# A new order for the first blocks of the input projection, and shared roots after them

### What is the reference?

```python
h = rmsnorm(x, norm_g) @ w_in
qa, ka, va, za, qb, kb, vb, zb, ga, gb = jnp.split(h, _split_points(), axis=-1)
qa = rmsnorm(qa.reshape(B, T, H_A, 2, DK_A), qn_g)
ka = rmsnorm(ka.reshape(B, T, H_A, 2, DK_A), kn_g)
va = va.reshape(B, T, H_A, DV_A)
```

### Which lines change?

The first four blocks take q of all, then k of all, then v of all, and each of these products is followed at once by its own root. Norms and transposes of blocks 2 to 5 are placed between them. From block 4 on, q and k are multiplied one after the other and share one Ln and one Exp over 16 columns; the factor of 1/8 that q's root had moves into q's gain. The q and k transposes become two steps, qtr and ktr, which both use bank 6; bank 7 joins the banks of the products. Eight blocks of x are asked for at the start (four of them in memory that the retention weights take later); the retention tables and the state are asked for after block 12's norm.

```diff
     def bank(self, kind):
         n = self.nbank[kind]
         self.nbank[kind] += 1
-        return 2 + n % 4 if kind == "p" else 6 + n % 2
+        return (2, 3, 4, 5, 7)[n % 5] if kind == "p" else 6 + n % 2
 
     def projections(self):
+        def project(b, what):
+            self.add("proj", b, what, self.bank("p"))
+            if what != "v":
+                self.add("roots", b, what, self.proj_bank(b, "q"), self.proj_bank(b, "k"))
...
+        for b in range(2):
+            self.add("norm", b)
+        for b in range(2):
+            turned(b)
+        project(0, "q")
+        project(1, "q")
+        for b in (2, 3):
+            self.add("norm", b)
+            turned(b)
+            project(b, "q")
+            self.add("qtr", b - 2)
+        self.add("norm", 4)
+        turned(4)
         for b in range(4):
-            self.add("norm", b)
-        for b in range(3):
-            self.add("xtr", b, b % 2)
-        for b in range(3):
+            project(b, "k")
+            if b < 2:
+                self.add("qtr", b + 2)
+            if b:
+                self.add("ktr", b - 1)
+        self.add("norm", 5)
+        turned(5)
+        for b in range(4):
+            project(b, "v")
+            if b == 1:
+                self.add("ktr", 3)
+        self.add("norm", 6)
+        for b in range(4, 17):
             self.add("proj", b, "q", self.bank("p"))
-        self.add("xtr", 3, 1)
-        for b in range(3):
             self.add("proj", b, "k", self.bank("p"))
...
+            if b > 4:
+                self.add("qtr", b - 1)
+            rows(b, 3)
+            self.add("roots", b, "qk", self.proj_bank(b, "q"), self.proj_bank(b, "k"))
+            turned(b + 2)
+            if b > 4:
+                self.add("ktr", b - 1)
+            project(b, "v")
+        self.add("qtr", 16)
+        self.add("ktr", 16)
...
     xin = [ar.take(1024, F32) for _ in range(4)]
+    xin += [WB[:, 8192 + 2048 * i:10240 + 2048 * i].bitcast(F32) for i in range(4)]
...
-            take(7, "kT", b)
+
+        def ktr(b):
+            nt = blk_info(b)[1]
+            take(6, "kT", b)
             e.wait_ge(*at("knb", b))
...
+        def roots(b, what, bq, bkk):
+            nt = blk_info(b)[1]
+            own = root_cols[what]
+            e.wait_ge(*at("ss8", b, what[-1]))
+            e.activation(out=rs8[0:nt, b % 2, own], in_=ss8[0:nt, b % 2, own], func=AF.Ln, bias=epscol[0:nt, 0:1],
+                         scale=1.0 / 64).then_inc(up("rs8", "rs8_ln", b, what), 1)
+            e.wait_ge(*at("rs8_ln", b, what))
+            e.activation(out=rs8[0:nt, b % 2, own], in_=rs8[0:nt, b % 2, own], func=AF.Exp, scale=-0.5
+                         ).then_inc(up("rs8", "rs8", b, what), 1)
...
-        load_x(2)
-        load_x(3)
+        for b in range(2, 8):
+            load_x(b)
```

More of the change, by code:

```diff
@@ new lines, in rows, with turned @@
+        def rows(b, ahead):
+            if b + ahead <= 16:
+                self.add("norm", b + ahead)
+        def turned(b):
+            if b <= 16:
+                self.add("xtr", b, b % 2)
+        for b in range(2):
[9 more added lines that the diff above has]
+            self.add("qtr", b - 2)
@@ L182, in projections, with proj_bank @@
-        self.add("qktr", 16)
+            if b > 4:
[8 more added lines that the diff above has]
+        self.add("ktr", 16)
+    def proj_bank(self, b, what):
+        for s in self.steps:
+            if s[0:3] == ("proj", b, what):
+                return s[3]
@@ L561, in _write_program, with x_slot @@
     rsx = ar.take(18, F32)
-    ss8 = ar.take(32, F32).rearrange("p (n g) -> p n g", n=4)
-    rs8 = ar.take(32, F32).rearrange("p (n g) -> p n g", n=4)
+    ss8 = ar.take(32, F32).rearrange("p (n g) -> p n g", n=2)
+    rs8 = ar.take(32, F32).rearrange("p (n g) -> p n g", n=2)
+    def x_slot(b):
+        return xin[b if b < 8 else b % 4]
     ar, ar2 = Area(WA[:, 0:8192]), Area(TMP)
@@ L645, in proj, with qtr @@
             ins.then_inc(up("proj_mm", what + "_mm", b), 1)
-        def qktr(b):
+        def qtr(b):
             nt = blk_info(b)[1]
@@ L654, in qktr @@
             ins.then_inc(up("qk_tr", "q_tr", b), 1)
-            take(7, "kT", b)
+        def ktr(b):
+            nt = blk_info(b)[1]
+            take(6, "kT", b)
             e.wait_ge(*at("knb", b))
             for h in range(4):
-                ins = e.transpose(out=banks_bf[7][:, h * 128:h * 128 + nt], in_=knb[b % 3][0:nt, h * 128:(h + 1) * 128],
+                ins = e.transpose(out=banks_bf[6][:, h * 128:h * 128 + nt], in_=knb[b % 3][0:nt, h * 128:(h + 1) * 128],
                                   identity=ident[0:nt, 0:nt])
@@ L880, in out @@
                 ins.then_inc(up("y_mm", "y_mm", b, half), 1)
-        do = {"xtr": xtr, "proj": proj, "qktr": qktr, "scores": scores, "values": values, "ct": ct, "za": za, "rq": rq,
+        do = {"xtr": xtr, "proj": proj, "qtr": qtr, "ktr": ktr, "scores": scores, "values": values, "ct": ct, "za": za, "rq": rq,
               "rk": rk, "rv": rv, "rz": rz, "rt": rt, "rs": rs, "ru": ru, "ro": ro, "rb": rb, "oa": oa, "gate_in": gate_in, "gate": gate,
@@ L901, in slot @@
         return normed_order.index(u) % 2
+    sq_order = [(s[1], s[2]) for s in steps if s[0] == "proj" and s[2] != "v"]
+    root_cols = {"q": slice(0, 8), "k": slice(8, 16), "qk": slice(0, 16)}
     def scalar_program(e):
@@ L908, in norm @@
             e.wait_ge(*at("xin", b))
-            e.activation(out=xjunk[0:nt, :], in_=xin[b % 4][0:nt, :], func=AF.Square, accum_out=ssx[0:nt, b:b + 1]
+            e.activation(out=xjunk[0:nt, :], in_=x_slot(b)[0:nt, :], func=AF.Square, accum_out=ssx[0:nt, b:b + 1]
                          ).then_inc(up("x_sq", "x_sq", b), 1)
@@ L934, in proj, with ktr @@
             if n >= 2:
[L935 to L946, removed]
+                e.wait_ge(*at("ss8", *sq_order[n - 2]))
+            e.activation(out=sq[n % 2][0:nt, :], in_=banks[bk][0:nt, :], func=AF.Square).then_inc(up("sq", "sq", b, what), 1)
+        def roots(b, what, bq, bkk):
[7 more added lines that the diff above has]
+                         ).then_inc(up("rs8", "rs8", b, what), 1)
+        def ktr(b):
             nt = blk_info(b)[1]
@@ L951, in qktr @@
             dst = kT_s[:, :, :] if b == 0 else kT[:, :, (b - 1) * 128:b * 128]
-            src = banks_bf[7][:, 0:512].rearrange("p (h t) -> p h t", h=4)[:, :, 0:nt]
+            src = banks_bf[6][:, 0:512].rearrange("p (h t) -> p h t", h=4)[:, :, 0:nt]
             e.mul(out=dst, in_=src, mul=qkg[:, 1:2]).then_inc(up("kT", "kT", b), 1)
@@ L1041, in gate @@
                          scale=0.5).then_inc(up("gate", "tgb", fb, t), 1)
-        do = {"norm": norm, "proj": proj, "qktr": qktr, "scores": scores, "za": za, "rz": rz, "rq": rq, "rv": rv,
+        do = {"norm": norm, "proj": proj, "roots": roots, "ktr": ktr, "scores": scores, "za": za, "rz": rz, "rq": rq, "rv": rv,
               "ro": ro, "oa": oa, "gate": gate}
@@ L1056, in vector_program @@
         e.memset(epscol[:, 0:1], EPS)
-        e.memset(epscol[:, 1:2], 64 * EPS)
         e.memset(ssx, 0.0).then_inc(up("setup", "ssx"), 1)
@@ L1078, in norm @@
                 e.wait_ge(*at("x_tr", b - 3))
-            e.scalar_tensor_tensor(out=xnb[b % 3][0:nt, :], in0=xin[b % 4][0:nt, :], scalar=rsx[0:nt, b:b + 1],
+            e.scalar_tensor_tensor(out=xnb[b % 3][0:nt, :], in0=x_slot(b)[0:nt, :], scalar=rsx[0:nt, b:b + 1],
                                    in1=gbc[0:nt, :], op0=ALU.mult, op1=ALU.mult).then_inc(up("xnb", "xnb", b), 1)
@@ L1104, in proj, with roots, qtr @@
             state["sq"] += 1
[L1105 to L1122, removed]
+            e.wait_ge(*at("sq", b, what))
+            e.tensor_reduce(out=ss8[0:nt, b % 2, root_cols[what]], in_=sq[n % 2][0:nt, :].rearrange("p (g d) -> p g d", g=8),
+                            axis=AX.X, op=ALU.add).then_inc(up("ss8", "ss8", b, what), 1)
+        def roots(b, what, bq, bkk):
+            nt = blk_info(b)[1]
+            e.wait_ge(*at("rs8", b, what))
+            for one in what:
+                scale = rs8[0:nt, b % 2, root_cols[one]].unsqueeze(2).to_broadcast([nt, 8, 64])
+                src = banks[bq if one == "q" else bkk][0:nt, :].rearrange("p (g d) -> p g d", g=8)
+                if one == "q":
+                    if b >= 3:
+                        e.wait_ge(*at("q_tr", b - 3))
+                    e.tensor_tensor(out=qnb[b % 3][0:nt, :].rearrange("p (g d) -> p g d", g=8), in0=src, in1=scale,
+                                    op=ALU.mult).then_inc(up("qn", "qn", b), 1)
+                else:
+                    if b:
+                        e.wait_ge(*at("kob", b - 1))
+                    e.tensor_tensor(out=knf[0:nt, :].rearrange("p (g d) -> p g d", g=8), in0=src, in1=scale, op=ALU.mult
+                                    ).then_inc(up("knf", "knf", b), 1)
+        def qtr(b):
             nt = blk_info(b)[1]
@@ L1125, in qktr @@
                 e.wait_ge(*at("consts"))
```

(42 more changed lines are left out.)

### What did one profiled run look like?

One profiled execution on the slowest core, in us unless ns is written; L12 is line 12 of the kernel. 1 busy time (PEld: TensorE's weight loads), 2 busy tenths in 40 slices (PEclk: granted clock), 3 DMA queues, 4 the chain that ended last, 5 costly groups with the idle time before them and its releaser, 6 DMA issues.

```text
span 870.9 us, 17380 instructions; the slowest of 8 cores (865.2 to 870.9 us)
## 1 busy us (share of the span) xinstructions
PE 724.2 (83%) x5366; PEld 400.5 (46%) x5366; DVE 353.0 (41%) x984; ACT 394.0 (45%) x762; POOL 273.8 (31%) x779
## 2 busy tenths in 40 slices
PE   0678888889888787898887868878799999999996
PEld 0234444345454444555454435444344444566643
DVE  2446666314344343544454354344422223322232
ACT  2345565466565556566465645644332220233300
POOL 1125444504262523425161134322622220122200
PEclk9989999999999999899799998989999999999999
DMA  8836886364040404404040030000593007400047
GB/s 185 208 105 139 215 184 147 96 75 59 5 50 1 50 3 49 49 2 50 1 50 1 2 56 1 2 1 1 117 166 70 0 1 242 134 1 2 1 121 254
DMA packets 42121, 63.03 MB, mean 72 GB/s; under 512 B 20144, under 2 KB 26416, under 8 KB 40624
## 3 DMA queue, kind: packets, MB, share of 16 engines
q0 software_dynamic: 24432, 25.33, 21.2%
q1 hardware_dynamic: 17600, 36.60, 13.1%
HBM read 69.29 MB, written 17.83 MB: 100 GB/s over the span
## 4 chain that ended last, share of the span: by engine, by line
PE 46%; issue 15%; DVE 11%; POOL 11%; ACT 9%; DMA 5%; POOLq 1%; DVEq 1%; SPq 0%; ACTq 0%
PE psall L622 10%; PE psall L867 7%; PE psall L852 6%; PE psall L846 6%; PE psall L878 4%; PE psall L717 4%; DMA KVQ<-x_p 3%; DVE OAB L1106 2%; PE psall L676 2%; DMA OAB<-x_p 2%; POOL smalls L1451 2%; POOL smalls L1445 2%; POOL smalls L1443 2%; POOL smalls L1447 2%; ACT TMP L909 2%
## 5 line engine op out<-in xcount | busy, mean ns | idle before, releaser
L965 ACT ACTIVATE TMP<-psall,btab 128x768 bf16<-128x768 f32 (+2 forms) x204 | 163.9, 829 | 93.8 <-PE psall L676 53.8
L622 PE MATMUL psall<-WB,XNT 128*128 128x512 bf16 (+1 forms) x408 | 103.8, 400 | 13.0 <-DVE TMP L1183 7.2
L717 PE MATMUL psall<-KVQ,TMP 128*128 128x129 bf16 x1088 | 98.4, 225 | 17.7 <-ACT TMP L965 16.6
L643 PE MATMUL psall<-WA,XNT 128*128 128x512 bf16 (+1 forms) x408 | 97.3, 391 | 0.0
L1341 DVE SCALAR_TENSOR_TENSOR TMP<-TMP,psall 128x512 f32<-128x512 f32 (+2 forms) x80 | 47.2, 594 | 118.5 <-PE psall L867 67.8
L717 PEld LDWEIGHTS psall<-KVQ,TMP 128*128 128x128 bf16 x1088 | 71.3, 99 | 47.3 <-issue 38.5
L1535 POOL TENSOR_TENSOR KVQ<-TMP 128x512 bf16<-128x512 f32 (+2 forms) x40 | 43.1, 1078 | 153.1 <-DVE TMP L1341 153.1
L1035 ACT ACTIVATE TMP<-psall,smalls 128x512 f32<-128x512 f32 (+2 forms) x40 | 24.5, 614 | 112.6 <-PE psall L846 112.6
L676 PE MATMUL psall<-KVQ 64*128 64x384 bf16 (+2 forms) x408 | 67.0, 325 | 0.0
L622 PEld LDWEIGHTS psall<-WB,XNT 128*128 128x128 bf16 (+1 forms) x408 | 38.5, 102 | 58.3 <-issue 24.8
L878 PE MATMUL psall<-WA,KVQ 128*128 128x512 bf16 (+1 forms) x272 | 60.8, 386 | 2.5 <-POOL KVQ L1535 2.5
(11 more groups left out here) (150 smaller groups left out, 1173.9 us busy)
## 6 DMA issues: line engine op xcount, KB each, us to landing
OAB<-x_p SPq DMA_DIRECT2D x16, 512.0 KB, 8.2
KVQ<-x_p SPq DMA_DIRECT2D x16, 512.0 KB, 5.3
WB<-w_in POOLq DMA_DIRECT2D x7, 1024.0 KB, 13.6
y_p<-KVQ SPq DMA_DIRECT2D x24, 256.0 KB, 3.4
k_p<-TMP SPq DMA_DIRECT2D x16, 256.0 KB, 2.6
v_p<-TMP SPq DMA_DIRECT2D x16, 256.0 KB, 3.2
WA<-ck POOLq DMA_DIRECT2D x8, 512.0 KB, 7.9
WA<-cv POOLq DMA_DIRECT2D x32, 128.0 KB, 7.7
```

Of the source, the lines that this page charges most:

```text
L622: ins = e.matmul(banks[bk][0:nt, :], lhsT=XNT[:, kc_, c0:c0 + nt], rhs=Wt[:, kc_, :], start=(kc_ == 0), stop=(kc_ == 7))
L643: ins = e.matmul(banks[bk][0:nt, :], lhsT=XNT[:, c, c0:c0 + nt], rhs=Wt[:, c, :], start=(c == 0), stop=(c == 7))
L717: ins = e.matmul(banks[4 + c][:, qi * 129:(qi + 1) * 129], lhsT=p[:, c * 384 + qi * 128:c * 384 + (qi + 1) * 128], rhs=V[:, j - 1, h, 0:12 ...
L965: ins = e.activation(out=p[:, 0:768].rearrange("p (c n) -> p c n", c=2)[:, :, c0:nq], in_=two[:, :, c0:nq], func=AF.Exp, bias=btab[:, col: ...
```

### What were the times without the change?

| what | value |
|---|---|
| median of 3 runs | 874.54 us (872.03 to 920.47) |
| profiled execution | 872.65 us |
| span of the slowest core in it | 870.9 us |
| TensorE busy | 724.2 us (83%) |
| ScalarE busy | 394.0 us (45%) |
| VectorE busy | 353.0 us (41%) |
| GpSimd busy | 273.8 us (31%) |

### Faster or slower?

Run time went up by 3.1%.

The changed kernel took 900.22 us (median; 899.65 to 902.37) against 874.71 us; the ratio to the kernel before is 1.0307, with an interval of 1.0276 to 1.0338: slower by about 27 us. In some executions of any of these kernels one die is granted a lower clock and the time is some per cent longer (920.47 us once for the kernel before); medians are over all executions, ratios and intervals leave those out. The forecast was 889 us with 898 as its upper end, so the direction was right and the time came out 11 us above the forecast; slower by over 2% had been given 0.39, and within 2% 0.57. The profiled execution took 902.37 us, its slowest core 900.8 us, which is 29.9 us more than the 870.9 us of the kernel before: this pair shows a somewhat larger loss than the medians do.

The account below looks back on a forecast made before the run. The prediction took TensorE, busy for 83% of the span, to bound the kernel. It summed 874.5 + 17 (block 4's later start) + 1 (constants) - 2 (blocks 4 to 16), rounded down to 889 us, range 875 to 898.

Parts of the forecast that it names:

- this chain: First blocks: root, norm, turn, product and root again run one after another, about 10.7 us a round.
- The early start: Start of the kernel: first product at an estimated 19 us instead of 26.8, once q weights are there, a gain of 8.
- block 4 would start near 80 us: First stretch: chained norms delay block 4's start to near 80 instead of 62.5 us, plus 17.
- two rounds for blocks 2 and 3: First stretch: blocks 2 and 3 each take a full round from root to root, about 10.7 us.
- 5 and 6 us of idle TensorE for norms 4 and 5: First stretch: TensorE idles some 5 and 6 us because norms 4 and 5 stand behind roots.
- Constants asked for late: Start: constants requested behind eight blocks of x may add 2 us; the sum took 1.
- Blocks 4 to 16: Second stretch, 7.8 us a block: cast wait of 1.2 us goes, shared-bank wait of 1.1 comes, minus 1 to 2 in all.
- one for the shared bank: Blocks 4 to 16: key transposes wait 1.1 us for square, sum and copy, as q and k transposes share bank 6.
- strongest way to the other side: Norms hide in the weights' wait, steady blocks take 6.6 us: 8 + 14 us off, 853 us; faster by over 2%: 0.04.
- the 1.5 us that the forecast rounded off: Whole sum: rounded down a little to 889 us for a chain that may overlap better.

### Why the forecast had the right side and too small a loss

**The main cause: norms queued behind roots.** Before, the norms of blocks 0 to 3 stood ahead of all products. The change places the norm of blocks 2, 3, 4 and 5 in the step list behind the root of the product before it, and ScalarE takes its steps in that order. Root, norm, scaling, transpose, copy, product, square and sum then form one chain, and blocks no longer overlap: the roots of blocks 1, 2 and 3 end at 26.08, 37.10 and 49.76 us. Block 4's q product starts at 86.7 us where it had started at 62.5, and those 24.2 us are most of the 29.9 us that lie between the two profiled executions. With only these four norms moved ahead, the kernel took 885.19 us (ratio to the kernel before 1.0126, against 1.0307 for the changed one), 15.8 us less, and block 4's q product started at 72.9 us. With the whole old order of the first blocks it took 882.18 us. These savings hold both parts of what a late norm costs, the waits and the lower clock after them; the two were not told apart. The forecast named this chain and gave a round (from one block's root to the next one's) as 10.7 us, put together from a single gap in the trace before; 11.0 was measured, and 12.7 for the one that also waited for the constants. The Trainium skill, page "TensorE: Matmul & The Clock Gate", section "Architectural detail: the array is 16× 32×32, not 1× 128×128", says that ScalarE and VectorE work strictly first in, first out; the trace agrees, with ScalarE idle for 7.21 us in the first of the two rounds while norm 3 stood in its list behind the square and the root of block 2's q. The x of block 3 had landed: with the norm placed ahead, its square ran at 23.47 us and not at 37.00.

**The early start was rightly seen, and lost.** The forecast let the first product start at 19 us instead of 26.8, as soon as the q weights are there; it started at 15.3, stood 2.1 us for the second half of the weights, and was done with blocks 0 and 1 by 24 us. None of that lead survived, since the next product hung on norm 2: block 2's q product started at 31.3 us, and the kernel before, which began 11 us later with its norms done, had started it near 32.

**The step that failed: block 4 would start near 80 us.** The sum had two rounds for blocks 2 and 3 and 5 and 6 us of idle TensorE for norms 4 and 5, and no term for the k products between those two gaps. What had a price came out nearly as forecast: the two rounds 2.3 us longer together, the gaps 5.6 and 4.8 us, the first two products 1.6 us earlier after their wait for weights. But the k products did not run at TensorE's own pace. From the first of them at 54.0 us to the end of the k transposes of block 2 at 71.9 us it took 17.9 us:

```profile
54.02 3.38 PE L683 MATMUL psall<-WA,XNT 128*64 128x512 bf16 x8
...
61.05 0.38 PE L692 MATMUL psall<-ident,OAB 128*128 128x128 bf16 x4 [1.59 <-DVE KVQ L1183]
63.82 0.37 PE L701 MATMUL psall<-ident,TMP 64*128 64x64 bf16 x4 [2.39 <-DVE KVQ L1183]
...
71.54 0.38 PE L701 MATMUL psall<-ident,TMP 128*128 128x128 bf16 x4 [2.04 <-POOL TMP L1473]
```

TensorE (L683 are its products, L692 the q and L701 the k transposes) waited 1.6 us for VectorE's copy of block 2's turned q, 2.4 us for that of block 3's, and 2.0 us for GpSimd's cast of k, 6.0 in all; and two of the four products ran at half pace (3.4 instead of 1.9 us), 3.0 more. These 9 us cover the 6.7 between the 80 forecast and the 86.7 measured; how much of them the 80 already held can't be told, as the forecast doesn't show how it is added up. The q and k transposes share a bank, each k product has a root of its own, and both pass VectorE in order: the forecast priced the shared bank in the steady blocks only and not here.

**Constants asked for late: the size held only while something else was late.** The forecast said that they may add 2 us and put 1 into its sum. In the changed kernel VectorE waited 1.8 us. Once the norms were ahead it waited 4.0 us, and putting the constants in front of four blocks of x saved 3.9 us. With only the order of the loads put back the kernel took 897.82 us, 2.5 us less and not clear of the noise, and TensorE still waited 2.5 us for weights: eight blocks of x at once hardly competed with them.

**Blocks 4 to 16: minus 1 to 2 us forecast, plus 1.6 us measured.** That the wait for GpSimd's cast (1.23 us a block) would go and one for the shared bank come instead was foreseen, at 1.1 us; it measured 1.51, and the period went from 7.81 only to 7.74 us. The terms given for it, square 0.6, sum 0.68 and copy 0.48 less 1.0 us of transposes, make 0.8 and not 1.1; in the trace the three span 1.8 us from 96.71 to 98.49 us, but 0.3 us pass between k's product and the square and 0.25 us between the copy and the k transposes, and the transposes hide only 0.8. The last blocks were forgotten: they have no norm and no x to transpose, and before the change they came 6.16 us apart (k transposes at 153.35, 159.51 and 165.67 us), while the changed kernel kept them at 7.74 and, at a lowered clock, 9.43 us. With the k transposes in a bank of their own the kernel took 884.49 us, 15.9 us less, and undisturbed blocks 6.08 us. So the block's new order with its shared root was worth up to 1.7 us a block (7.81 to 6.08), and the shared bank took all of it. Against the kernel before the bank is no great loss, since its wait came in the place of another. Between the profiled executions with and without the shared bank 14.6 us lie in blocks 4 to 16, 2.9 ahead of them and 1.9 behind. The forecast's strongest way to the other side had steady blocks at TensorE's own pace, 6.6 us each; it was the shared bank that barred this.

**The untouched rest: no term in the forecast, 4.1 us measured.** The granted clock in the changed kernel was 0.65 and 0.69 from 190 to 210 us, where the kernel before had entered that stage at 0.83 (160 to 170 us) and then ran at 1.00 (170 to 190 us). By medians over the eight cores the rest took 702.4 us before and 705.7 us in the changed kernel, so the slowest core is no exception. In the other variants the rest, with the same instructions, took between 702.2 and 707.0 us on the slowest core. Why the clock was lowered there was not tried, and 4.1 us stay unexplained.

**Do the parts account for the whole?** Between the two profiled executions the changed kernel lost 29.9 us: 24.2 in the start (forecast 17, and 1 for the constants), 1.6 in blocks 4 to 16 (forecast minus 2) and 4.1 in the rest (forecast nothing). With the 1.5 us that the forecast rounded off, these are misses of 6.2, 3.6, 4.1 and 1.5 us, the 15.4 between 14.5 and 29.9; the medians, with a loss of 25.5 us, show 11 of it. With the four norms ahead, the constants ahead of four blocks of x and the k transposes in a bank of their own, the kernel took 865.39 us, ratio 0.9897: without these three the loss is gone, and the change is 9 us faster than the kernel before.

### What carries over to other kernels?

Where one list of steps drives several engines, ask for each new place of a step what stands ahead of it in the queue of every engine that does it, and not only of the one that is meant to gain. A step that needs nothing but loaded data belongs ahead of the steps that wait for results; a small load that an in-order engine meets early belongs ahead of large ones that are needed late. And when a buffer is given away to lengthen one rotation, follow the two users that now share another: the hand-over between them passes through a third engine's queue.

### What did the runs show of the hardware that was not expected?

In this kernel TensorE paid twice for its waits: for the idle time, and for the slower products after it. In the changed kernel the granted clock was 0.57 from 26 to 50 us and 0.73 from 50 to 80 us, against 0.86 and 0.99 before. Here the stretches of the changed kernel, in the same columns as above:

```profile
26.00:50.00 24.00, 9.03 (x39) 4.13 (x40) 7.28 (x11) 5.61 (x16) 0.00 (x0) 0.57 0.49 112
50.00:80.00 30.00, 15.93 (x73) 7.57 (x75) 12.32 (x22) 8.75 (x23) 7.35 (x8) 0.73 0.20 59
```

After 5.4 us of idle time, eight transposes and another 0.9 us idle, the eight matmuls of block 2's q product took 3.57 us, 0.43 us from one to the next, which is 512 columns at 1.2 GHz; in steady blocks eight took 1.89 us. Since the product lay in the chain, that round was longer by 1.7 us for it. The Trainium skill, page "TensorE: Matmul & The Clock Gate", section "What's actually happening", says that the low level is the default and that activity lifts it; the trace agrees: the very first product, at 15.3 us, has 0.43 us from one matmul to the next too, and in blocks 4 to 16, where no wait is longer than 2 us, the granted clock is 0.96.

The second surprise is that the shared bank cost the same whether or not the norms and constants were late: 15.9 us with them as changed, 16.1 us with them moved ahead, each good to about 3 or 4 us. A chain could have hidden one wait behind another. They act in different stretches, and the traces show it: with norms and constants ahead, block 4's q product starts near 70.4 us instead of 86.7, and blocks still come 7.74 us apart; with the bank changed alone it starts near 83.8 us, and undisturbed blocks come 6.08 us apart.
